# Where eight matrix-vector units sit in the order of a two-block transformer kernel: among the first or the second layer of its first feed-forward

**Profiler page.** How to read it: one execution, slowest core, us unless ns; L and a number is a source line. 1 busy time by engine, 2 the same in 40 slices (tenths; PEclk the granted TensorE clock), 3 DMA queues, 4 the chain that set the end, 5 groups by cost and what they waited for, 6 DMA issues and landing times.

```text
span 2566.2 us, 34660 instructions
## 1 busy us (share of the span) xinstructions
PE 2515.3 (98%) x13771; PEld 2122.9 (83%) x13771; DVE 1490.3 (58%) x2853; ACT 1130.9 (44%) x2177; POOL 436.3 (17%) x515
## 2 busy tenths in 40 slices
PE   6999999999999999999999999999999999999998
PEld 6876777898888978877887988889898887988888
DVE  5476976665433499888764743335635744743333
ACT  4365444453332435563664643324534453643322
POOL 2233342100000155543000100000000100100000
PEclk9999999999999999999999999999999999999999
DMA  9432244434433233113421333333321442333332
GB/s 287 127 91 79 62 109 119 134 94 129 117 97 99 77 106 99 50 58 107 123 81 54 88 99 99 98 93 87 90 75 34 133 122 58 91 99 96 94 98 91
DMA packets 455074, 253.05 MB, mean 99 GB/s; under 512 B 16458, under 2 KB 449310, under 8 KB 454911
## 3 DMA queue, kind: packets, MB, share of 16 engines
q1 hardware_dynamic: 451615, 243.18, 33.1%
q0 software_dynamic: 3152, 7.59, 1.2%
q10 hardware_dynamic: 144, 0.07, 0.0%
HBM read 247.99 MB, written 2.80 MB: 98 GB/s over the span
## 4 chain that ended last, share of the span: by engine, by line
PE 89%; DVE 6%; ACT 2%; issue 1%; DMA 1%; SPq 1%; POOL 0%; DVEq 0%; POOLq 0%
PE ps L1054 21%; PE ps L1056 20%; PE ps L1062 20%; PE ps L971 3%; PE ps L969 3%; PE ps L967 3%; PE ps L1241 1%; PE ps L985 1%; PE ps L1584 1%; PE ps L1606 1%; PE ps L987 1%; PE ps L1256 1%; PE ps L1097 1%; PE ps L998 1%; PE ps L1100 1%
## 5 line engine op out<-in xcount | busy, mean ns | idle before, releaser
L1054 PE MATMUL ps<-XH,wh 128*128 128x512 f32 x1784 | 711.5, 399 | 5.3 <-ACT wh L1808 4.4
L2671 DVE TENSOR_TENSOR w_r<-w_f,wh 128x512 fp32r<-128x512 f32 (+1 forms) x621 | 405.9, 696 | 452.1 <-ACT wh L1808 451.2
L1056 PE MATMUL ps<-XL,wh 128*128 128x512 f32 (+1 forms) x1664 | 651.2, 391 | 0.2 <-DVE XL L3190 0.2
L1808 ACT ACTIVATE wh<-w_f 128x512 fp32r<-128x512 f32 (+1 forms) x783 | 443.7, 616 | 365.7 <-PE ps L1062 196.0
L1062 PE MATMUL ps<-XH,w_r 128*128 128x512 f32 x1784 | 464.2, 390 | 0.6 <-DVE w_r L2671 0.6
L1054 PEld LDWEIGHTS ps<-XH,wh 128*128 128x128 f32 x1784 | 334.4, 187 | 94.4 <-issue 15.8
L1062 PEld LDWEIGHTS ps<-XH,w_r 128*128 128x128 f32 x1784 | 333.3, 187 | 74.1 <-DVE w_r L2671 1.7
L1056 PEld LDWEIGHTS ps<-XL,wh 128*128 128x128 f32 (+1 forms) x1664 | 311.8, 187 | 68.3 <-issue 1.9
L1056 PE MATMUL ps<-arena_r,wh 128*128 128x512 f32 (+1 forms) x808 | 295.9, 372 | 0.1
L3850 POOL TENSOR_TENSOR w_r<-w_f,wh 128x256 fp32r<-128x256 f32 (+1 forms) x314 | 235.4, 780 | 354.4 <-ACT wh L1808 354.4
L1054 PE MATMUL ps<-arena_r,wh 128*128 128x512 f32 (+1 forms) x598 | 221.3, 378 | 2.1 <-ACT wh L1808 2.1
(11 more groups left out here) (441 smaller groups left out, 4018.8 us busy)
## 6 DMA issues: line engine op xcount, KB each, us to landing
w_f<-in_mlp_w SPq DMA_DIRECT2D x126, 512.0 KB, 4.1
w_f<-in_w_ff SPq DMA_DIRECT2D x63, 512.0 KB, 4.0
w_f<-in_w_in SPq DMA_DIRECT2D x49, 512.0 KB, 3.9
w_f<-in_ada_w SPq DMA_DIRECT2D x35, 512.0 KB, 4.2
w_f<-in_even_w_in SPq DMA_DIRECT2D x35, 512.0 KB, 3.8
w_f<-in_odd_w_in SPq DMA_DIRECT2D x23, 512.0 KB, 3.8
w_f<-in_even_w_out SPq DMA_DIRECT2D x16, 512.0 KB, 4.1
w_f<-in_xa_w_v SPq DMA_DIRECT2D x16, 512.0 KB, 3.6
```

Source lines behind the costliest of these rows:

```text
L1054: e.matmul(b, hi[:, k, :], xh, start=u.first and k == 0, stop=False)
L1056: e.matmul(b, hi[:, k, :], xl, start=False, stop=False)
L1808: e.activation(high_flat(u)[:, s], flat(u, 0)[:, s], ACT.Copy).then_inc(act.sem, act.up("high", u.n, i))
L2671: e.tensor_tensor(low[:, s], raw_[:, s], high[:, s], ALU.subtract).then_inc(dve.sem, dve.up("low", u.n, i))
```

**Old kernel.**

| what | before |
|---|---|
| median of three runs | 2565.02 us |
| span of the profiled execution | 2566.2 us |
| TensorE busy | 2515.3 us, 98% of the span |
| VectorE busy | 1490.3 us, 58% |
| ScalarE busy | 1130.9 us, 44% |
| GpSimd busy | 436.3 us, 17% |
| chain that ended last | PE 89%, DVE 6%, ACT 2%, issue 1%, DMA 1% |
| data moved | 253.05 MB, mean 99 GB/s |

**Computes.**

```python
cond = jax.nn.silu(c)
mod = (cond @ ada_w[l] + ada_b[l]).reshape(B, 6, D_MODEL)[:, :, None, :]
shift1, scale1, gate1 = mod[:, 0], mod[:, 1], mod[:, 2]
shift2, scale2, gate2 = mod[:, 3], mod[:, 4], mod[:, 5]
...
u2 = rmsnorm(x, norm_mlp[l]) * (1.0 + scale2) + shift2
h = jnp.square(jax.nn.relu(u2 @ w_ff1[l]))      # 1024 -> 4096
x = x + gate2 * (h @ w_ff2[l])                  # 4096 -> 1024
return rmsnorm(x, norm_final)
```

**Modification.** The eight late ada units leave the plan of the first layer. They are inserted into the plan of the second layer, where one stands behind each of its first eight split units, and a new step "ada end" behind the ninth makes the last sum over partitions (`ada_total(47)`), which stood between the two layers. TensorE's and VectorE's programs follow that step. The ring slots of all units between the two places are numbered anew by the same rule.

```diff
     def mlp(stage, w1, w2, x):
         plans[stage, "ff1"] = after_norm((stage, "ff1"), columns_of(("ff1", stage), w1, 0, FF, x))
+        parts = [(w2[i * D:(i + 1) * D, :], ("f", stage, i)) for i in range(4)]
+        before_norm((stage, "ff2"), in_parts(("ff2", stage), parts, (range(4), range(4, KC - TAIL), range(KC - TAIL, KC))))
         if stage == 0:
             for j, u in enumerate(ada[ADA_LATE:]):
-                plans[stage, "ff1"].insert(4 + 4 * j, u)
-        parts = [(w2[i * D:(i + 1) * D, :], ("f", stage, i)) for i in range(4)]
-        before_norm((stage, "ff2"), in_parts(("ff2", stage), parts, (range(4), range(4, KC - TAIL), range(KC - TAIL, KC))))
+                plans[stage, "ff2"].insert(1 + 2 * j, u)
+            plans[stage, "ff2"].insert(1 + 2 * len(ada[ADA_LATE:]), Step("ada end"))
...
                 while steps:
                     u = steps.pop(0)
-                    if isinstance(u, Step):
+                    if isinstance(u, Step) and u.name == "ada end":
+                        ada_total(47)
+                    elif isinstance(u, Step):
                         memory_turn(u.name[1], u.m)
...
             run((0, "ff1"))
-            ada_total(47)
             run((0, "ff2"))
...
+                    if isinstance(u, Step) and u.name == "ada end":
+                        ada_total(47)
+                        continue
                     if isinstance(u, Step):
                         memory_part(u.name[1], u.m)
...
                 run((st, "ff1"))
-                if st == 0:
-                    ada_total(47)
                 todo = list(range(EARLY, FC))
```

**Predicted.** TensorE was taken to bound both layers, without slack. Late split units and a last wait in the second layer, together 18.8 us, gave 2565 + 19 = 2584 us; the stated forecast was 2583 us, range 2574 to 2593.

**After the run.** The edit cost 0.68% of the run time.

The changed kernel takes 2584.07 us (median of four runs, 2578.84 to 2585.98) against 2565.87 us for the kernel before in the same comparison. The ratio is 1.0068, with a 95% interval of 1.0056 to 1.0081: 18.2 us slower by the medians. The profiled execution took 2583.6 us, with a span of 2581.9 us.

What follows compares the result with a forecast made beforehand.

Steps and rivals of the forecast that it cites:

- Its own terms: Second layer: late starts of the fifth to ninth split units plus a final TensorE wait, together 18.8 us.
- the loop: Second layer: load, rounding, low part and ada sum wait on one another through the raw slots, about 8.8 us a unit.
- the bound: Both layers: TensorE is busy throughout at clock 1.00 and wants a split unit every 5.44 us.
- one turn of the loop: Second layer: 3.9 us load, 2.0 rounding and low part, 2.6 ada sum; with hand-overs about 8.8, some 10.1 with hidden activations.
- the last three lags of the rounding behind TensorE: Second layer: the seventh to ninth split units each come 3.4 us late.
- a last wait of 3.4 us: End of the ada units: TensorE waits some 3.4 us more because VectorE has the last sum ready late.
- nearly nothing: First layer: the gain from moving the ada units out, as it already runs at TensorE's rate; no figure given.

**Why the prediction was right in its size, and where its steps missed.**

The prediction was 2583 us (2574 to 2593) and slower; measured were 2584.07 us, 18.2 us above the kernel before. Its own terms, 18.8 us on 2565, add up to 2584, and nothing in it leads from there to 2583.

**The main cause.** A split unit is a block of weights that is rounded, gets its low part from VectorE and then feeds 24 products of TensorE; an ada unit is a block that VectorE sums in eight operations, after which TensorE sums the partitions with two narrow products. With an ada unit behind every split unit, the five raw slots tie loads, low parts and ada sums into a loop: VectorE sums an ada unit behind the low part of the split unit two ahead, the next split block is loaded into the slot that this sum frees, and its low part stands ahead of the next sum. A turn took 8.1 us where TensorE needs 5.9 us. With VectorE's sum put ahead of the low part, all else alike, the kernel took 2564.92 us (ratio to the kernel before 0.9998, 0.9989 to 1.0008), though the DMA then moved 151 GB/s while these units ran (701 to 771 us of the span), against 128. With the ada loads cut to an eighth it still took 2582.37 us. With each ada sum cut to four of its eight operations it took 2574.29 us: the length of the sum counts, as a link of the turn. So the cause is the order of waits that closes the loop, not the amount of traffic or of VectorE's work.

**Right: the bound and the loop.** The prediction said that TensorE was the bound and had no slack to give anything back. After the ninth split unit, the stretch up to the next norm took 132.4 us against 132.2, so the loss stayed whole. It named the loop with its four links, load 3.9 us, 0.74 us until the low part starts, 1.29 us for the low part, and the ada sum.

**Mis-sized: one turn of the loop.** It was put at 8.8 us, and at 10.1 while VectorE still splits hidden activations. Measured were 10.8 and 9.5 us for the first two turns and 8.0 to 8.2 for the others. The ada sum had been added up from the durations of its rows, two of 0.28 and six of 0.345 us, 2.6 us. But back-to-back operations of VectorE start before the last one's recorded end: the chain gives them 0.39 + 1.57 = 1.96 us. The first turn was longer because its load took 5.52 us. TensorE's own work between two ada units, on the other hand, was put at 5.44 us and was 5.9, as the narrow products were left out. By both, each of the last three lags of the rounding behind TensorE came out too long: 3.4 us forecast, 2.1 to 2.3 in the trace.

**Missed: where TensorE waits.** The prediction let each split unit start when it was rounded, with the fifth 0.6 us late, the sixth 4.6, the next three 3.4 each, and a last wait of 3.4 us for the final sum over partitions. In the trace there is no wait at the end: the last sum was ready at 766.7 us and TensorE came to it at 771.2. Instead it waited six times, ahead of the fourth to the ninth split unit, 10.9 us in all. The step that failed was the reading of TensorE's order: at each ada unit it makes the narrow products of the ada unit before, and they stand ahead of the next split unit. The ninth split unit started with the seventh sum (763.5 us, 764.0 with the narrow products), 3.9 us after it was rounded (760.1 us), and that hold replaced the one foreseen at the end. With the narrow products moved one ada unit further back the kernel took 2580.95 us (ratio 1.0054, 1.0036 to 1.0071), some 3 us less by the medians (the two intervals overlap, so this size is likely and not shown), and TensorE waited for the rounding.

**Missed: the clock.** None of its fall was foreseen. The granted clock fell in three places between 701.5 and 771.6 us, each time within 2 us after one of TensorE's six waits had ended (waits of 3.14, 1.93 and 1.95 us); behind the other three (1.70, 0.43 and 1.75 us) it stayed up. The stretches that hold them, with the clock behind the count of products:

```profile
720.00:730.00 10.00, 7.83 (x28) 0.83 0.39 105
730.00:740.00 10.00, 6.97 (x33) 1.00 0.38 105
740.00:750.00 10.00, 9.57 (x37) 0.83 0.50 136
750.00:760.00 10.00, 8.25 (x39) 1.00 0.63 173
760.00:770.00 10.00, 8.05 (x31) 0.83 0.60 158
```

and in the chain of waits the products of the ninth split unit run at the lower of the two levels, 1.2 GHz, and then again at 2.4:

```profile
766.63 0.43 PE ps L1055
767.06 0.43 PE ps L1057
767.48 0.42 PE ps L1063
767.90 0.24 PE ps L1055
768.14 0.23 PE ps L1057
```

The first two falls added nothing to the path: a wait of TensorE for the loop came behind each, and the loop holds no product of TensorE. The third came when the loop was over, and about nine products of 0.43 us in place of 0.23 are 1.8 us on the path. The Trainium skill, in "TensorE: Matmul & The Clock Gate" (Part 1, "What's actually happening"), tells of a clock that is throttled by default and released by activity; the trace agrees in so far as the clock was 1.00 in the 176.6 us ahead of this place and in the 132.4 us behind it, in which TensorE did not wait. With VectorE's sum put first it was 1.00 in this place too.

**Why the sum came out.** The prediction also left out the narrow products, 0.47 us for each ada unit (three split units and one ada unit take 16.8 us in the first layer of the kernel before, and three times 5.44 are 16.3). They made the first layer 3.7 us shorter, which it had called nearly nothing, and the second longer by as much, so this omission cancels in the total. Added up from the trace, without the loop the ninth split unit would have started after eight split units and seven pairs of narrow products, at 701.5 + 8 x 5.44 + 7 x 0.47 = 748.3 us. It was rounded at 760.1 us, 11.8 late, where the forecast lags of the fifth to the ninth add up to 15.4. The narrow products held it for 3.9 us more, to 764.0, where the forecast had 3.4 at the end. The clock adds 1.8. That makes 17.5 us, against 18.8 forecast and 17.4 by the trace: 3.7 us less in the first layer and 21.1 more in the first nine split units of the second. So the total came out near the forecast partly by luck: lags that were put too long, and a fall of the clock that was left out, cancelled in part.

**What to carry to other kernels.**

Where a ring of buffers serves two kinds of user, follow one slot through every engine's program order and add up the turn: who frees it, and what stands ahead of that in the freeing engine's order. If that includes a wait for a later load into the same ring, the turn has to be shorter than the work of the bound engine between two such slots, however idle each engine looks. Two remedies each cost nothing here: let the freeing engine do its short job first (2564.92 us), or put more work of the bound engine between two of them (2565.81 us).

**What the runs showed of the hardware.**

A 512 KB load into a freed slot took 3.9 to 4.3 us in most turns. The first one issued behind a sum took 5.52 us in the changed kernel, 5.18 us when the ada loads were 64 KB each, and 4.63 us with the narrow products one ada unit later, where another load took 6.00 us; with the sums cut to four operations none took more than 4.3 us. What makes such a load long stays open; cutting the ada traffic to an eighth did not end it. With VectorE's sum put first, 151 GB/s were moved in the stretch, and TensorE never waited.

The granted clock fell to its lower level behind three of TensorE's six waits, of 3.14, 1.93 and 1.95 us, and not behind those of 1.75, 1.70 and 0.43 us. Products of 128 x 512 then started 0.43 us apart, against 0.23 at the higher level. The Trainium skill, in "TensorE: Matmul & The Clock Gate" ("Wait — 56ns, not 53.3ns?"), gives 426.7 ns from start to start for 512 columns at 1.2 GHz and 215.7 ns at 2.4 GHz. The trace agrees with the first; for the second it has 227 ns here (24 products in 5.44 us), and the measured figure decides.

Operations of VectorE that follow one another without a pause start sooner than their recorded durations tell: the six that are recorded with 0.35 us each took 1.57 us of the chain, 0.26 us each.
